# Decoder layer in float32: second feed-forward pair as eight products, another order of the first transposes, and half of the cache pages issued by GpSimd

**Trace summary.** How to read it: one execution, slowest core, us unless ns; L and a number is a source line. 1 busy time by engine, 2 the same in 40 slices (tenths; PEclk the granted TensorE clock), 3 DMA queues, 4 the chain that set the end, 5 groups by cost and what they waited for, 6 DMA issues and landing times.

```text
span 967.3 us, 18657 instructions
## 1 busy us (share of the span) xinstructions
PE 941.2 (97%) x7371; PEld 917.7 (95%) x7371; DVE 625.1 (65%) x1212; ACT 416.5 (43%) x784; POOL 73.7 (8%) x105
## 2 busy tenths in 40 slices
PE   6999999999999899999999998999999999999998
PEld 6999989999988889899999998999999999999998
DVE  5835556444887473453536679899657998458863
ACT  7433233444554351322222555555324655226553
POOL 0100023011210200020203000000000000000000
PEclk9999999999999999999999999899999999999999
DMA  8593326432311668222222252422321324213212
GB/s 246 125 293 55 47 81 102 155 111 78 93 43 35 163 182 222 64 87 89 87 89 86 88 194 109 166 96 88 131 88 50 125 89 131 88 45 100 86 34 93
DMA packets 104913, 104.78 MB, mean 108 GB/s; under 512 B 11130, under 2 KB 101752, under 8 KB 104492
## 3 DMA queue, kind: packets, MB, share of 16 engines
q1 hardware_dynamic: 101224, 92.51, 32.1%
q0 software_dynamic: 3552, 11.08, 4.1%
q10 hardware_dynamic: 52, 0.01, 0.0%
HBM read 97.74 MB, written 15.45 MB: 117 GB/s over the span
## 4 chain that ended last, share of the span: by engine, by line
PE 85%; DVE 5%; SPq 3%; ACT 3%; issue 2%; DMA 2%; POOL 0%; ACTq 0%; DVEq 0%
PE acc L659 37%; PE acc L1378 36%; SPq L891 3%; PE acc L1404 1%; PE acc L1278 1%; PE acc L1254 1%; PE acc L1132 1%; PE acc L1121 1%; PE acc L1092 1%; PE acc L1238 1%; PE acc L1493 1%; ACT h_hi L1879 1%; PE acc L1266 1%; DMA vrow<-in_mlstm_gain 0%; DMA F_all<-F 0%
## 5 line engine op out<-in xcount | busy, mean ns | idle before, releaser
L659 PE MATMUL acc<-h_hi,w_hi 128*128 128x288 f32 (+1 forms) x816 | 257.8, 316 | 0.7 <-DVE w_lo L642 0.6
L659 PE MATMUL acc<-h_lo,w_hi 128*128 128x288 f32 (+1 forms) x816 | 235.6, 289 | 0.0
L659 PE MATMUL acc<-h_hi,w_lo 128*128 128x288 f32 (+1 forms) x800 | 230.6, 288 | 0.0
L659 PEld LDWEIGHTS acc<-h_hi,w_hi 128*128 128x128 f32 x816 | 154.7, 190 | 8.7 <-issue 4.6
L659 PEld LDWEIGHTS acc<-h_lo,w_hi 128*128 128x128 f32 x816 | 154.9, 190 | 4.1 <-issue 2.4
L659 PEld LDWEIGHTS acc<-h_hi,w_lo 128*128 128x128 f32 x800 | 151.3, 189 | 0.0
L632 ACT ACTIVATE w_hi<-raw 128x1024 fp32r<-128x1024 f32 (+1 forms) x67 | 70.6, 1054 | 181.9 <-PE acc L659 181.5
L1378 PE MATMUL acc<-h_hi,w_hi 128*128 128x272 f32 x408 | 119.5, 293 | 3.1 <-DVE wx_lo L2086 2.7
L1378 PE MATMUL acc<-h_hi,w_lo 128*128 128x272 f32 x408 | 119.0, 292 | 0.0
L1378 PE MATMUL acc<-h_lo,w_hi 128*128 128x272 f32 x408 | 118.8, 291 | 0.0
L1801 ACT ACTIVATE w_hi<-raw 128x512 fp32r<-128x512 f32 (+1 forms) x108 | 66.6, 621 | 79.6 <-PE acc L1378 75.6
(11 more groups left out here) (404 smaller groups left out, 2029.8 us busy)
## 6 DMA issues: line engine op xcount, KB each, us to landing
raw<-in_w_in SPq DMA_DIRECT2D x25, 1024.0 KB, 6.6
raw<-in_w_gate_up SPq DMA_DIRECT2D x22, 1024.0 KB, 5.1
raw<-in_w_down SPq DMA_DIRECT2D x8, 1024.0 KB, 5.1
rev<-tab POOLq DMA_DIRECT2D x1, 4352.0 KB, 20.6
ring<-in_cache_dsa_kv SPq DMA_DIRECT2D x4, 1024.0 KB, 7.3
raw<-in_w_out SPq DMA_DIRECT2D x4, 1024.0 KB, 5.3
out<-in_cache_dsa_kv SPq DMA_DIRECT2D x2, 2016.0 KB
ring<-in_cache_moba_k SPq DMA_DIRECT2D x48, 64.0 KB, 2.9
```

The costliest lines, as they stand in the source:

```text
L659: ins = nc.tensor.matmul(acc[:, bank, 0:HALF[half]], a[:, k, :], two(b[:, kx + k, :], half), start=first and k == k0 and c == 0, stop=last ...
```

**Timings so far.**

| what | value |
|---|---|
| time, median of 3 runs | 967.43 us (967.28 to 968.71) |
| time of the profiled execution | 969.11 us |
| span in the profile | 967.3 us |
| mean granted TensorE clock | 0.993 of full speed |
| busy PE / DVE / ACT / POOL | 941.2 / 625.1 / 416.5 / 73.7 us |
| chain that ended last | PE 85%, DVE 5%, SPq 3%, ACT 3%, issue 2%, DMA 2% |
| first 16 transposes of token tiles (L1423) | 3.68 us |
| issue of the 12 mask tiles by GpSimd (L1040) | 6.49 us |

**Task.**

```python
def merge_and_ffn(x, ya, yb, yc, oa, gates, gain, wa, wb, wc, wo, g_ffn, w_gu, w_dn):
    ...
    x = x + merged @ wo
    h = rmsnorm(x, g_ffn)
    a, u = jnp.split(h @ w_gu, 2, axis=-1)
    return x + (jax.nn.silu(a) * u) @ w_dn

def moba_sample(q, k, v, past_k, past_v, bias_tab):
    P, T = past_k.shape[1], q.shape[1]
    kb, vb, kmean = moba_blocks(jnp.concatenate([past_k, k.astype(past_k.dtype)], axis=1),
                                jnp.concatenate([past_v, v.astype(past_v.dtype)], axis=1))
    ksel = min(MOBA_TOPK, kb.shape[1])
    pos = P + jnp.arange(T, dtype=jnp.int32)
    return moba_queries(q.astype(jnp.float32), pos, kb, vb, kmean, bias_tab, ksel)

def gather_pages(pool, page_table):
    g = pool[page_table]
    return g.reshape(g.shape[0], g.shape[1] * g.shape[2], g.shape[3], g.shape[4])

def sample_layer(x, lw, st_C, st_n, st_m, bufs_in, pool_k, pool_v, page_table, bias_b, bias_c):
    mix_a, oa, (qb, kb, vb), (qc, kc, vc), gates = project(x, g_mix, w_in_l, b_if_l)
    ya, C, n, m = mlstm(qa, ka, va, ia, fa, st_C, st_n, st_m)
    ...
    yc = moba_sample(qc, kc, vc, gather_pages(pool_k, page_table), gather_pages(pool_v, page_table), bias_c)
    x = merge_and_ffn(x, ya, yb, yc, oa, gates, gain, wa, wb, wc, wo, g_ffn, w_gu, w_dn)
    return x, (C, n, m), bufs, kc, vc
```

**Change tried.** Three things are done. Pair 1 of the feed-forward part takes eight products (`EIGHT = (0, 1)`), so nothing of it is held back, the first pair of seven is pair 2, and the two claiming matmuls ahead of pair 1 go away. At the start, the eight transposes of token tile 0 stand ahead of the transpose of the gains. Of the 16 pages of each of the six paged ring tiles, SyncE issues 0 to 7 and GpSimd 8 to 15, with semaphores of their own (`pages_in`); on GpSimd the pages of ring tiles 1 and 3 stand ahead of the mask tiles, those of 5 and 6 behind them, and those of 9 and 11 behind the zeroing of `Ppad`.

```diff
--- before.py
+++ after.py
@@ -370,7 +370,7 @@
 
         KPS = (4, 4, 3)
         FIRST = (0, 4, 8)
-        EIGHT = (0,)
+        EIGHT = (0, 1)
         pairs, seven = [], set()
 
         def gate_or_up(kind, c, j):
@@ -803,7 +803,17 @@
         ring_in = [sem(f"ring_in{i}") for i in range(4)]
         ring_count = []
         for n, (_, q) in enumerate(ring_order):
-            ring_count.append((ring_count[n - 4] if n >= 4 else 0) + (16 if q < 3 else 256))
+            ring_count.append((ring_count[n - 4] if n >= 4 else 0) + (16 if q < 3 else 128))
+        pages_in = [sem(f"pages_in{i}") for i in range(4)]
+        pages_count = {}
+        for n, (what, q) in enumerate(ring_order):
+            if q >= 3:
+                pages_count[what, q] = 128 * sum(qq >= 3 for _, qq in ring_order[n % 4:n + 1:4])
+
+        def pages_ready(eng, what, q):
+
+            if q >= 3:
+                eng.wait_ge(pages_in[ring_order.index((what, q)) % 4], pages_count[what, q])
 
         def ring_tiles(what, q):
             n = ring_order.index((what, q))
@@ -863,7 +873,7 @@
                     sp.dma_start(G[:, :, :].rearrange("p h t -> p (h t)"), X["gd"].broadcast_to([P, HA * TP])).then_inc(sem("g_in"), 16)
                     yield T_BLK + 1
                     pages = [sp.value_load(I["page_table"][n // 2:n // 2 + 1, n % 2:n % 2 + 1], min_val=0, max_val=19)
-                             for n in range(16)]
+                             for n in range(8)]
 
                     when = (0.4, 0.41, 0.42, 0.43, 1.7, 2.05, 2.35, 2.7, 3.05, 3.4, 4.8, 4.9)
                     for n, time in enumerate(when):
@@ -886,7 +896,7 @@
                             sp.dma_start(ring[n % 4][:, 0:c, :], src[:, :, s, :]).then_inc(ring_in[n % 4], 16)
                         else:
                             cache = I["cache_moba_k"] if what == "k" else I["cache_moba_v"]
-                            for m, page in enumerate(pages):
+                            for m, page in enumerate(pages[0:8]):
                                 src = cache[0, bass.ds(page, 1)].rearrange("o p h d -> p (o h d)")
                                 sp.dma_start(ring[n % 4][:, m, :], src[:, P * (q - 3):P * (q - 2)]).then_inc(ring_in[n % 4], 16)
                     for g in range(3):
@@ -1030,6 +1040,20 @@
                 pool.wait_ge(sem("new4"), 2)
                 set_to(Qs[:, :, :], 0.0, "qs")
                 pool.wait_ge(sem("o_mm"), ND + len(segs))
+                pages = [pool.value_load(I["page_table"][n // 2:n // 2 + 1, n % 2:n % 2 + 1], min_val=0, max_val=19)
+                         for n in range(8, 16)]
+
+                def later_pages(n):
+
+                    what, q = ring_order[n]
+                    cache = I["cache_moba_k"] if what == "k" else I["cache_moba_v"]
+                    for m, page in enumerate(pages):
+                        src = cache[0, bass.ds(page, 1)].rearrange("o p h d -> p (o h d)")
+                        pool.dma_start(ring[n % 4][:, 8 + m, :], src[:, P * (q - 3):P * (q - 2)]).then_inc(pages_in[n % 4], 16)
+
+                pool.wait_ge(sem("v_stored"), 32 * 6)
+                later_pages(1)
+                later_pages(3)
                 set_to(S4[0:HD, 0, 0:P], NEG, "s4")
                 for head in range(HEADS):
                     half, q = divmod(head // 2, 3)
@@ -1039,8 +1063,15 @@
                                   [[4 * REV_W, NB], [REV_W - 1, TB], [1, w + TB]])
                     pool.dma_start(S4[r0:r0 + TS, q, 2 * P - w:2 * P + TB], src).then_inc(sem("mask_in"), 16)
 
+                pool.wait_ge(sem("kt_tr"), k_ends[1])
+                later_pages(5)
+                pool.wait_ge(sem("kt_tr"), k_ends[2])
+                later_pages(6)
                 pool.wait_ge(sem("qk4"), len(k_steps))
                 set_to(Ppad[:, :, :, :], 0.0, "ppad")
+                later_pages(9)
+                pool.wait_ge(sem("pv_mm"), pv.index((ring_order[7][1], NC4[ring_order[7][1]] - 1)) + 1)
+                later_pages(11)
                 for k in range(KD):
                     if k < KD - 2:
                         for c in (1, 2):
@@ -1308,6 +1339,7 @@
                             pe.wait_ge(sem("kt_ev"), n - 2)
                         tiles, done, count = ring_tiles("k", q)
                         pe.wait_ge(done, count)
+                        pages_ready(pe, "k", q)
                         for c in range(4):
                             ins = nc.tensor.transpose(acc[:, K_BANK[n % 3], P * c:P * (c + 1)], tiles[:, NC4[q] * batches[0] + c, :], ident)
                         ins.then_inc(sem("kt_tr"), 1)
@@ -1343,11 +1375,6 @@
                         ins = nc.tensor.matmul(acc[0:n, OLD[4], 300 + i:301 + i], ssq[:, P * i:P * i + n], ones[:, 0:1], start=True, stop=True,
                                                skip_group_check=True)
                     ins.then_inc(sem("ssq_mm"), 1)
-
-                def claim(n):
-
-                    for name in ("b", "c"):
-                        nc.tensor.matmul(bank(n, name), h8_hi[:, 0, 0, 0:P], h8_hi[:, 0, 0, :], start=True, stop=True)
 
                 def product(i):
 
@@ -1372,7 +1399,7 @@
                     if opens:
                         bank_free(pe, n, name)
                     for k in range(k0, k1):
-                        if n <= 1 or kind == "down":
+                        if n <= 2 or kind == "down":
                             pe.wait_ge(b_lo, 2 * KD + b_ready(q0 + k, slot))
                         for z, (a, b) in enumerate(((hi, b_his), (hi, b_los), (lo, b_his))):
                             ins = nc.tensor.matmul(bank(n, name), a[:, k, :], b[:, k, slot, :], start=opens and k == k0 and z == 0,
@@ -1400,6 +1427,7 @@
                                 yield T_SA + T_P + 0.06 + (j + b / NB) * D_PV
                             if b == 0:
                                 pe.wait_ge(done, count)
+                                pages_ready(pe, "v", q)
                                 pe.wait_ge(sem("pp_done"), j + 1)
                             ins = nc.tensor.matmul(out4(q), Ppad[:, j % 2, b, :], tiles[:, NC4[q] * b + c, :],
                                                    start=b == 0 and j in (0, 4), stop=False, skip_group_check=True)
@@ -1426,9 +1454,9 @@
                             ins.then_inc(sem("x_tr"), 1)
 
                 pe.wait_ge(sem("con_in"), 16)
+                x_turned(0, range(KD))
                 pe.wait_ge(sem("vec_in"), 64)
                 nc.tensor.transpose(acc[:, 7, 0:26], vrow[:, :], ident[0:26, 0:26]).then_inc(sem("v_tr"), 1)
-                x_turned(0, range(KD))
                 x_turned(1, range(KD))
                 pe.wait_ge(sem("vecs_done"), 1)
                 pe.wait_ge(sem(f"x_in{NT}"), 16)
@@ -1477,10 +1505,9 @@
                     side.until(tm(i))
                     if i == 0:
                         pe.wait_ge(acc_ev, n_sum - 4)
-                    if i == opening[1, 1]:
+                    if i == opening[1, EIGHT_P[0]]:
                         pe.wait_ge(acc_ev, n_sum)
                         pe.wait_ge(sem("std_done"), 5)
-                        claim(1)
                     product(i)
 
                 def out_rows(i):
```

**Estimate beforehand.** It took TensorE to bound the kernel nearly everywhere, so its stops and slow stretches count. Feed-forward -3.2, cache pages -3.5 and start +0.5 us sum to -6.2 us, or 961.2 us, range 957.0 to 965.6 us.

**After the run.** The kernel now needs 1.0% more time.

| what | before | after |
|---|---|---|
| time, median of 6 runs | 967.20 us | 976.91 us |
| ratio, 95% interval | 1 | 1.0101 [1.0087, 1.0115] |
| span in the profile | 967.3 us | 973.9 us |
| start of the sample part (SyncE issues the first ring tile) | 318.5 us | 318.3 us |
| first feed-forward product | 583.0 us | 594.8 us |

The kernel is 9.7 us slower. By these two traces the stage with the sample part takes 12.0 us more (264.5 to 276.5 us from its start to the first feed-forward product), and the feed-forward stage 5.2 us less.

What follows compares the result with a forecast made beforehand.

Steps and rivals of the forecast that it cites:

- The way that the prediction called the strongest to end slower: Feed-forward gap moves to pair 2, GpSimd's pages delay masks, start costs 1 us: about 970 us; chance of slower 0.05.
- The split of the pages: Sample part: half the pages on GpSimd, each tile out in about half the time, -3.5 us of 6.5 us waits.
- The second pair: Feed-forward pair 1 with eight products: weight-operand wait and slow clock behind it go, net -3.2 us.
- low clock: Feed-forward, behind the 2.7 us TensorE gap: granted clock 0.56 over 5 us costs another 1.8 us, which should go.
- the eighth product: Feed-forward pair 1: 12 more matmuls at 0.123 us each, +1.5 us.
- two small matmuls: Ahead of feed-forward pair 1: dropping the two claiming matmuls saves 0.2 us.
- The start: Kernel start: gains come behind eight transposes, so the first activations come about 0.5 us later, +0.5 us.

**Why the prediction was wrong.**

The prediction said 961.2 us, 6.2 us faster; measured were 976.91, 9.7 us slower.

**The main cause.** Moving half of the cache pages to GpSimd also moved eight register loads of page numbers there, and they stood behind the last attention output, right where the pages are needed. They took 19.4 us in a row (318.3 to 337.7 us, two memory reads for each page), the first paged key tile was complete at 344.6 us, and TensorE stood still for 14.9 us. When it began again the granted clock stood at 0.50 (1.2 GHz), which cost about 1.1 us more, an estimate from 34 matmuls in 5 us where the kernel without the wait does 44. The changed kernel with nothing but these loads moved into an idle stretch of GpSimd had no such wait and took 959.13 us, against 968.29 us for the kernel before on the same chip. With the page part alone, the same move brought the time from 979.97 to 963.29 us, 16.7 us less.

**The step that failed.** For the page part the prediction said that, with half the pages on GpSimd, each tile is out in about half the time. It counted only the issue of the DMAs and took for granted that both queues can start at the same time; what GpSimd must do before its first DMA was put at nothing, without a reason. That term measured 19.4 us. Its price could be read in the trace of the kernel before, in the rows of SyncE's own loads (count, least/median/longest ns, first and last start):

```profile
L865 SPq TENSOR_LOAD <-in_page_table_ptr x16: 833/842/1705, 229.6 to 257.4; - x16
L865 SPq TENSOR_LOAD <-in_page_table x16: 463/464/1247, 231.3 to 258.4; - x16
```

Sixteen pages took SyncE 29.5 us there (229.6 to 259.1), 1.84 us each; the kernel before loads them about 60 us ahead of their use, where nothing waits for them. Its first paged tile was then issued as soon as the sample part began:

```profile
319.18 10.17 SPq L891 DMA_DIRECT2D ring<-in_cache_moba_k  x16
```

Eight loads at 1.84 us are 14.7 us. From the end of the loads to GpSimd's eighth page it was 4.8 us (337.7 to 342.5), so even at SyncE's price the tile would have been out at about 337.8 us (318.3 + 14.7 + 4.8), where SyncE alone had it out at 329.3. By this estimate it comes 8.5 us later, more than the 6.2 us of the whole forecast, so the sum would have been slower and not faster. The way that the prediction called the strongest to end slower named other causes, late mask tiles and a VectorE that falls behind one feed-forward pair later. Neither was found: the masks came later, but no engine waited for them, and TensorE's wait for the low part of a weight operand did not come back at the next pair.

The Trainium skill, on its page "DMA: Bandwidth & Descriptors", section "Latency and other measured facts", puts the floor of a `tensor_load` at about 600 ns. The trace has 464 ns for most reads of an entry, which is below that, and 842 ns for most reads of its address; by both, one page number costs more than a microsecond. The same section says that the latency of HBM is higher under load. Here the eight loads in GpSimd's idle time took 16.1 us (288.0 to 304.1), with medians of 877 and 484 ns; those beside the ring transfers took 19.4 us, with medians of 980 and 554 ns. That agrees in direction, but the traffic was not varied by itself, and the longest single read, 2.77 us, is one in the idle stretch.

**The split of the pages.** Predicted: 3.5 us of the 6.5 us that TensorE waits for cache tiles come back. With the page part alone and the loads out of the way the kernel took 963.29 us against 968.29, a gain of 5.0 us with an interval of 3.1 to 7.5 us, which holds the 3.5. Of the waits for cache tiles only the first, 1.7 us, was left, so 4.8 us of them had gone, and the sample part was 4.3 us shorter in the trace (264.5 to 260.2 us). The mechanism was right once both queues can start, and the term was somewhat too small.

**The second pair.** Predicted for eight products in place of seven: -3.2 us, from 2.7 us of wait and 1.8 us of low clock removed, against 1.5 us for the eighth product and 0.2 us saved on two small matmuls. With this part alone the kernel took 965.11 us against 968.29, a ratio of 0.9972 [0.9954, 0.9991], so 2.7 us by the ratio. The wait is gone in every kernel that has the eight products, and VectorE does not fall behind one pair later. The low clock was not a fixed cost. A kernel with the same wait of 2.7 us kept the full clock behind it, and its feed-forward stage took 381.1 us, against 384.3 in the profile before and 379.1 with eight products in three profiles. So the part is worth 2.0 us where the clock stays up and 5.2 us against the one profile where it fell. The low clock cost 3.2 us there, not 1.8. That the forecast of 3.2 lies close to the measured gain is in part luck, as it charged the low clock to every execution and priced it too low.

On "TensorE: Matmul & The Clock Gate", section "Part 1: The HAM clock gate", the Trainium skill gives the clock two states, 1.2 and 2.4 GHz; the 0.50 and the 1.00 of the windows here agree, and by that rule values between them are windows with some of each. It also says that the number of slow matmuls at the start of a kernel differs from run to run. The low clock in the middle of this kernel behaves in that way too: the mean granted clock of 20 executions of the kernel before went from 0.991 to 1.000.

**The start.** Predicted: +0.5 us. The transposes began at 5.74 in place of 7.03 us, the first split of the activations at 9.75 in place of 9.46, and the first product at 15.11 in place of 14.95, with all engines starting 0.12 us later in that trace. So the activations came about 0.2 us later, and the product no later than the trace as a whole. One thing more differs: TensorE was done with the first tiles earlier and then waited 0.6 and 1.3 us for what came next, and the granted clock fell behind these gaps. Over the first 20 us (columns: us, PE, PEld, DVE, ACT, POOL busy, PEclk, DMA, GB/s) the kernel before and the changed one had:

```profile
0.00:20.00 20.00, 13.18 (x72) 12.11 (x73) 10.43 (x25) 13.82 (x31) 2.37 (x11) 1.00 0.93 270
0.00:20.00 20.00, 12.39 (x71) 11.02 (x71) 10.12 (x25) 13.44 (x30) 2.37 (x11) 0.91 0.92 271
```

It was 0.91 in the changed kernel with the loads early as well, and 1.00 in the four profiles with the old order; that the gaps are the cause was not tested. No cost of it is seen later: the sample part began at 318.3 and 317.9 us with the new order, and at 317.7 to 320.8 us with the old. The start was not run alone. The other two parts with early loads add up to 968.29 - 5.0 - 3.2 = 960.1 us by the medians, and the whole change with early loads took 959.13. Each of these gains is known to some 2 or 3 us, so a cost of 0.5 us could not be told from nothing.

**The sum.** By the medians, pages with late loads (+11.7 us) and the pair (-3.2 us) give +8.5 us, against a measured +9.7. By the ratios it is 10.9 - 2.7 = 8.2 us. Either way what is left lies within the intervals.

**What to carry to other kernels.**

Work moved to another engine's queue brings its setup along: look for what the old engine did once, far ahead of its use (here 16 register loads in 29.5 us, for which nothing waited), and price it at the place where the new engine will do it. A load of a register from memory belongs in idle time of its engine before the wait that opens the critical stretch, not behind it. Where a gap is followed by a low clock in a single profile, count the gap as the gain and the clock as a possible extra, and look at the mean clock of the other executions.

**What the runs showed of the hardware.**

- A page number read into a register of a queue costs two reads in a row: medians of about 0.84 and 0.46 us on SyncE, and 0.88 and 0.48 us on GpSimd when little else ran. Eight page numbers took GpSimd 16.1 us then, and 19.4 us beside heavy ring traffic.
- The same 2.7 us gap of TensorE was followed by a granted clock of 0.56 over 5 us in one execution and of 1.00 in two others with seven products in the pair, so one profile does not give the price of such a gap.
- GpSimd issued page DMAs with addresses from registers 0.58 us apart for the key pages (15 in 8.70 us) and 0.53 us apart for the value pages (8 in 4.21 us), and its fixed mask tiles 0.54 us apart (12 in 6.49 us).
